# Changing the cost model that fixes the instruction order of a four-layer backbone, and the place of eight modulation slabs

**Profiler page.** The page is one execution under the profiler, slowest core; times in us unless marked ns, Lnnn a source line. Parts: engine busy times, 40 slices in busy tenths (PEclk is TensorE's granted clock), DMA queues, the critical chain, the costliest instruction groups (busy, mean ns, idle before and its releaser), DMA issues.

```text
span 3378.5 us, 49914 instructions; the slowest of 8 cores (3370.5 to 3378.5 us)
## 1 busy us (share of the span) xinstructions
PE 3005.6 (89%) x17840; PEld 1413.8 (42%) x18160; DVE 1796.6 (53%) x2689; ACT 1226.6 (36%) x1925; POOL 466.4 (14%) x438
## 2 busy tenths in 40 slices
PE   2785999999988787899999889999999788799996
PEld 1333455555443333455554334444444333244442
DVE  1552366666522675466564444566652275466666
ACT  3763611111632663211116665211125166311113
POOL 2101500000410121100004003100014002200000
PEclk9997999999998988999999999999999999899998
DMA  9218244433225644444522022354522663222202
GB/s 200 49 16 127 29 65 74 65 63 51 34 58 107 126 102 61 58 64 69 76 32 38 13 32 38 56 85 62 86 38 49 119 142 65 38 38 38 38 13 100
DMA packets 210768, 220.66 MB, mean 65 GB/s; under 512 B 12896, under 2 KB 183392, under 8 KB 210528
## 3 DMA queue, kind: packets, MB, share of 16 engines
q0 software_dynamic: 143136, 147.97, 30.4%
q1 hardware_dynamic: 67392, 69.47, 8.0%
HBM read 347.96 MB, written 17.40 MB: 108 GB/s over the span
## 4 chain that ended last, share of the span: by engine, by line
PE 76%; ACT 7%; DMA 5%; issue 4%; DVE 4%; POOL 3%; SPq 0%; ACTq 0%; DVEq 0%; POOLq 0%
PE ps L245 76%; ACT H L245 3%; POOL TMP L245 2%; ACT P L245 2%; DMA wr<-w_mod 2%; DMA g<-gscratch 1%; DVE yb L245 1%; DMA X<-xT 1%; DMA wr<-w_out 1%; DVE P L245 1%; ACT yb L245 1%; DVE outb L245 1%; ACT RST L245 1%; ACT L245 0%; SPq L245 0%
## 5 line engine op out<-in xcount | busy, mean ns | idle before, releaser
L245 PE MATMUL ps<-H,wr 128*128 128x512 bf16 (+1 forms) x6486 | 1399.5, 371 | 62.7 <-ACT H L245 39.2
L245 DVE SCALAR_TENSOR_TENSOR X<-ps,MODV,X 128x512 f32<-128x512 f32 (+1 forms) x1296 | 901.8, 718 | 234.5 <-PE ps L245 166.1
L245 PEld LDWEIGHTS ps<-H,wr 128*128 128x128 bf16 x6624 | 649.8, 99 | 774.6 <-issue 89.1
L245 PE MATMUL ps<-hid,wr 128*128 128x512 bf16 (+1 forms) x4513 | 960.0, 368 | 5.4 <-issue 0.2
L245 ACT ACTIVATE RB<-ps 128x512 f32<-128x512 f32 (+1 forms) x648 | 370.0, 572 | 1548.8 <-PE ps L245 1526.3
L245 DVE TENSOR_TENSOR hid<-RB 128x512 bf16<-128x512 f32 (+1 forms) x576 | 385.1, 670 | 717.7 <-ACT RB L245 717.2
L245 PEld LDWEIGHTS ps<-hid,wr 128*128 128x128 bf16 x4608 | 451.4, 98 | 491.1 <-issue 7.3
L245 POOL TENSOR_TENSOR TMP<-X,RST 128x512 f32<-128x512 f32 (+1 forms) x272 | 329.8, 1240 | 550.9 <-ACT RST L245 451.6
L245 ACT ACTIVATE H<-TMP,AB 128x512 bf16<-128x512 f32 (+1 forms) x296 | 225.6, 775 | 128.0 <-POOL TMP L245 106.7
L245 POOL DMA_DIRECT2D wr<-w x64 | 52.7, 824 | 1179.8 <-PE ps L245 1179.2
L245 ACT ACTIVATE P<-ps 128x512 bf16<-128x512 f32 x320 | 166.7, 608 | 64.5 <-PE ps L245 64.4
(11 more groups left out here) (81 smaller groups left out, 1361.4 us busy)
## 6 DMA issues: line engine op xcount, KB each, us to landing
wr<-w POOLq DMA_DIRECT2D x64, 1024.0 KB, 10.8
wr<-w_mod POOLq DMA_DIRECT2D x48, 1024.0 KB, 11.1
g<-gscratch SPq DMA_DIRECT2D x256, 135.0 KB, 3.7
wh<-pw POOLq DMA_DIRECT2D x22, 512.0 KB, 8.9
X<-xT SPq DMA_DIRECT2D x4, 2048.0 KB, 28.0
wr<-pw POOLq DMA_DIRECT2D x8, 1024.0 KB, 9.9
gscratch<-gst SPq DMA_DIRECT2D x64, 128.0 KB, 1.7
outT<-outb SPq DMA_DIRECT2D x4, 2048.0 KB, 7.1
```

Source lines behind the costliest of these rows:

```text
L245: ins = getattr(e, it[1])(*it[2], **it[3])
```

**Old kernel.**

| what | before |
|---|---|
| time, median of 3 runs | 3384.62 us (3383.82 to 3416.61) |
| profiled execution, time / span of its slowest core | 3380.08 us / 3378.5 us |
| spans of the cores | 3370.5 to 3378.5 us |
| TensorE busy (matmul) | 3005.6 us, 89% of the span |
| VectorE / ScalarE / GpSimd busy | 1796.6 / 1226.6 / 466.4 us |
| mean granted TensorE clock, slowest core | 0.959 |
| chain that ended last | PE 76%, ACT 7%, DMA 5%, issue 4%, DVE 4%, POOL 3% |

**Reference program.**

```python
for l in range(DEPTH):
    mod = silu(c) @ w_mod[l] + b_mod[l]
    sh1, sc1, g1, sh2, sc2, g2 = split(mod, 6)
    hx = modulate(rms_norm(x, norm1_g[l]), sh1, sc1)
    if l % 2 == 0:   # pooling | windowed GQA with context keys and sink
        out_x, out_c = even_mixer(hx, hc, ...)
    else:            # pointwise + GLU, depthwise conv 31, LayerNorm, swish, pointwise
        out_x = conformer_conv(hx, ...)
    x = x + g1 * out_x
    x = x + g2 * sq_relu_mlp(modulate(rms_norm(x, norm2_g[l]), sh2, sc2), mlp_w1[l], mlp_w2[l])
    ...              # the same for the context tokens while a later layer reads them
return rms_norm(x, final_g)
```

**Change tried.** The planner keeps, beside `wt` (when a region's last write is visible), `wo`, which is 0 where the writer was TensorE; a TensorE write to a region, and the question whether a region may be overwritten, go by `wo`. So the plan no longer charges a wait between matmuls that accumulate in one bank. Side tasks may be queued `LAG` = 1 us (5 us for SyncE) before their engine is free, the planned weight rate goes from 200 to 300 GB/s and that of SyncE's loads from 165 to 220 GB/s. The bank `pg` of the gated projection is held until it is read; K and Q of latent tiles of an even layer wait in the plan for the last ReLU of the MLP before. The eight late slabs of layer 0 go to priority 1, once the projection `U` of context block 16 is done.

```diff
--- before.py
+++ after.py
@@ -41,6 +41,7 @@
         self.wt = np.zeros((NQUAD, ngran), np.float64)
         self.rt = np.zeros((NQUAD, ngran), np.float64)
         self.owner = np.zeros((NQUAD, ngran), np.int32)
+        self.wo = np.zeros((NQUAD, ngran), np.float64)
 
 class Sched:
     MAXID = 72
@@ -134,7 +135,7 @@
                 r = s.lastr[:, q0:q1, a:b].max(axis=(1, 2))
                 np.maximum(need, w, out=need)
                 np.maximum(need, r, out=need)
-                t = max(t, s.wt[q0:q1, a:b].max(), s.rt[q0:q1, a:b].max())
+                t = max(t, (s.wo if eng.name == "pe" else s.wt)[q0:q1, a:b].max(), s.rt[q0:q1, a:b].max())
         for k in keys_r:
             for i, c, tt in self.keyw.get(k, ()):
                 need[i] = max(need[i], c)
@@ -156,7 +157,7 @@
             sp, q0, q1, iv, tid, nm = self.region(ap)
             s = self.ps if sp else self.sb
             for a, b in iv:
-                t = max(t, s.wt[q0:q1, a:b].max(), s.rt[q0:q1, a:b].max())
+                t = max(t, s.wo[q0:q1, a:b].max(), s.rt[q0:q1, a:b].max())
         return t
 
     def _waits(self, eng, need):
@@ -191,6 +192,7 @@
                 s.lastr[:, q0:q1, a:b] = 0
                 s.lastw[i, q0:q1, a:b] = cnt
                 s.wt[q0:q1, a:b] = t
+                s.wo[q0:q1, a:b] = 0.0 if who.name == "pe" else t
                 s.rt[q0:q1, a:b] = 0
                 s.owner[q0:q1, a:b] = tid
         for k in keys_r:
@@ -231,7 +233,7 @@
         start = max(q.free, t + 0.06)
         q.free = start + (0.5 if qn == "sp" else 0.9)
         if qn == "sp":
-            self.pipe = max(start + 2.0, self.pipe) + nbytes / 165e3
+            self.pipe = max(start + 2.0, self.pipe) + nbytes / 220e3
             self._rec(ch, ch.count, ins, outs, kr, kw, self.pipe + 0.5)
         else:
             self._rec(ch, ch.count, ins, outs, kr, kw, start + 2.5 + nbytes / 200e3)
@@ -340,7 +342,7 @@
                     continue
                 t = (ins() if callable(ins) else sd.ready(ins, ())) if ins else 0.0
                 e[4] = t
-            st = max(sd.E[eng].free, t)
+            st = max(sd.E[eng].free - (5.0 if eng == "sp" else LAG), t)
             if best is None or st < best[0]:
                 best = (st, i)
         return best
@@ -402,7 +404,8 @@
                 self.done.add(u.tok)
 
 SLACK = 0.8
-WRATE = 200e3
+LAG = 1.0
+WRATE = 300e3
 STALL = 0.25
 
 class Weights:
@@ -865,7 +868,7 @@
                         if hc == 3 and ti == tiles[-1][3]:
                             W.release(wh[("w1", e_)])
                     return Unit(f, needs=(("H", l, 1, ti),) + tuple(first), ins=[H[:, 7, t0:t0 + n]], nb=1,
-                                ok=lambda: ("w1", e_) in wh or W.room(2), wt=lambda: 0.0 if ("w1", e_) in wh else W.peek(8, 512))
+                                tok=("relu", l) if i == len(seq) - 1 and hc == 3 else None, ok=lambda: ("w1", e_) in wh or W.room(2), wt=lambda: 0.0 if ("w1", e_) in wh else W.peek(8, 512))
 
                 def s2(i, oc):
                     e_, (t0, n, s, ti) = seq[i]
@@ -958,7 +961,7 @@
                             wh[sx] = W.get(wsl(pw1[i2], sx * 512, (sx + 1) * 512), 8, 512)
                         sl = wh[sx][0]
                         cc = c % 2
-                        pg = bk.take()
+                        pg = bk.take(True)
                         for k in range(8):
                             mm(pg[:, 0:n], sl[:, k, 256 + cc * 128:384 + cc * 128], H[:, k, t0:t0 + n], k == 0, k == 7, k == 7)
                         pa = bk.take()
@@ -971,6 +974,7 @@
                         cnt["g"] += 1
                         ACT(sg_, pg[:, 0:n], AF.Tanh, scale=0.5)
                         STT(GST[gi][:, 0:n], sg_, 1.0, pa[:, 0:n], ALU.add, ALU.mult)
+                        bk.free(pg)
                         sd.dma("sp", ch_gst[gi], gd[c * 128:(c + 1) * 128, gcol[si]:gcol[si] + n], GST[gi][:, 0:n], ins=[GST[gi][:, 0:n]],
                                kw=[("g", l, c, si)], nbytes=n * 256)
                         key = ("g", l, c, si)
@@ -1094,6 +1098,7 @@
                 wh = {}
                 cnt = {"ub": 0, "rope": 0, "pp": 0, "pl": 0}
                 last = (("mlp", l - 1, 7, 3),) if l else ()
+                relu = (("relu", l - 1),) if l else ()
 
                 def anycp(out, in_):
                     if sd.E["act"].free < sd.E["dve"].free:
@@ -1163,7 +1168,7 @@
                             rope(pb, n, KT[:, t0:t0 + n], ("K", l, ti))
                         else:
                             anycp(KT[:, t0:t0 + n], pb[:, 0:n])
-                    return Unit(f, needs=(("H", l, 0, ti), ("pwt", l)), ins=[H[:, 7, t0:t0 + n]], nb=1, tok=("K", l, ti) if s else None,
+                    return Unit(f, needs=(("H", l, 0, ti), ("pwt", l)) + (relu if s == 0 else ()), ins=[H[:, 7, t0:t0 + n]], nb=1, tok=("K", l, ti) if s else None,
                                 ok=lambda: cnt["rope"] < 2 and ("kv" in wh or W.room(1)), wt=lambda: wwt("kv", 256))
 
                 def Vt(tile):
@@ -1204,7 +1209,7 @@
                     if qi >= 2:
                         pt = segs[qi - 2]
                         prev = (("sc", l, (pt[0] + pt[1]) // 128 - 1),)
-                    return Unit(f, needs=(("H", l, 0, ti),) + prev, ins=[H[:, 7, t0:t0 + n]], nb=1, tok=("Q", l, ti, c) if s else None,
+                    return Unit(f, needs=(("H", l, 0, ti),) + (relu if s == 0 else ()) + prev, ins=[H[:, 7, t0:t0 + n]], nb=1, tok=("Q", l, ti, c) if s else None,
                                 ok=lambda: cnt["rope"] < 2 and ("q" in wh or W.room(1)), wt=lambda: wwt("q", 512))
 
                 ublk = [sg[0] // 128 + j for sg in segs for j in range(sg[1] // 128)]
@@ -1391,8 +1396,8 @@
             QN = fl.stream(0)
             qm0 = fl.stream(1)
             modulation(0, (0, 4), qm0, lambda j: ())
-            qm1 = fl.stream(6.5)
-            modulation(0, (4, 12), qm1, lambda j: (("x", 3),))
+            qm1 = fl.stream(1)
+            modulation(0, (4, 12), qm1, lambda j: (("x", 3), ("U", 0, 16)))
             fl.later(load_rest, "sp", needs=(("mod", 0, 3),))
             fl.later(lambda: ab_finish(0, 0), "dve", ("ab", 0, 0), needs=(("mod", 0, 3),))
             fl.later(lambda: ab_finish(0, 1), "dve", ("ab", 0, 1), needs=(("mod", 0, 11),))
```

**Outcome.** The edit saved 4.9% of the run time.

The changed kernel takes 3217.61 us (median of 4 runs, 3213.8 to 3220.77) against 3384.23 us of the kernel before beside it: a ratio of 0.9508, with a 95% interval from 0.9489 to 0.9526. It is faster by 4.9%, about 167 us, and lies 27 us under the range of the prediction. In some executions of five of the eight kernels of this document, that of before among them, the cores of one die or of both ran 3 to 17% longer; every ratio here leaves those executions out.

The account below looks back on a forecast made before the run. TensorE was taken to bound the kernel, busy 3005.6 of 3378.5 us, with only idle time and the lower clock that goes with it to win. 3384.6 - 25 (slabs) - 50 (plan) = 3310 us, range 3245 to 3370.

Parts of the forecast that it names:

- 25 us for bringing the loads of eight modulation slabs under attention: Layer 0, 277 to 322 us: slabs queued in the mixer overlap attention; about 25 of 32 us idle time comes back.
- 50 us for a plan with a true matmul cost: Convolution layers and norms: more filling between dependent steps saves 50 us, a third of 152 us waits for ACT H, g, ysq.
- The premise: Accumulating matmuls: sixteen take 3.61 us, 0.23 us each; the old plan charged 0.216 plus 0.23 us wait, about twice that.
- The reading behind the 25 us: Layer 0, 277 to 322 us: TensorE busy 12.8 of 45 us, as eight slabs, then w_out, load with nothing else queued.
- The waits of the first four slabs: First four slabs: their waits, some 43 of the 60.5 us, were to stay.
- The feared return of waits behind the slabs: Moved slabs: the rest of 32 us idle time returns as waits of slabs following too closely while the input loads.
- The way to a slower kernel: TensorE arrives before slabs, g loads, norm pieces: 25 us stay lost, waits grow about 45 us, near 3430 us; chance 0.08.

**Why the prediction was too cautious.**

The prediction had two terms on 3384.6 us: 25 us for bringing the loads of eight modulation slabs under attention, and 50 us for a plan with a true matmul cost, a third of the 152 us that TensorE waited for normalised tiles, convolution inputs and squared values. It gave 3310 us; 3217.6 us were measured.

- **Main cause.** The true cost of accumulating matmuls in the plan carries most of the gain. With it alone (and the held bank and the wait for the last ReLU that it needs, which were not tried singly) the kernel took 3281.9 us (0.9693, 104 us); the whole change without it took 3352.8 us (0.9899), so it is worth some 132 of the 167 us within the whole (0.9899 less 0.9508, of 3384 us). The premise was right: in the trace after the change, 32 matmuls of 512 columns follow each other in 6.91 us (the starts of the two rows below), 0.216 us each, while the old plan charged 0.216 plus 0.23 us. The Trainium skill, "TensorE: Matmul & The Clock Gate", section "Back-to-back issue gap", gives N / 2.4 + 2.5 ns as the gap of an isolated matmul, 216 ns for 512 columns, and about 131 ns for a sustained stream of weight loads and matmuls; this stream, at a granted clock of 1.00, took the 216 ns.

```profile
408.04 7.07 PE L247 MATMUL ps<-H,wr 128*128 128x512 bf16 x32
414.95 7.07 PE L247 MATMUL ps<-hid,wr 128*128 128x512 bf16 x32
```

- **The step that failed: a third of three waits, 50 us, for the true cost.** The mechanism, a plan that kept ready work back, was right; the term was mis-sized, 104 us alone and some 132 us within the whole. It counted only the waits for normalised tiles, convolution inputs and squared values. With the true cost alone these fell from 152 to 110 us, near the 50 us taken, but the waits for VectorE's copy of the convolution's output rose from 15 to 45 us, and the gain came from waits that the term left out: those for masked probabilities of the attention fell from 28.2 to 4.8 us, and those for the weights of the slabs and of the output projection from 72 to 42 us. By stretches it gave, alone, 48 us from the start to the first MLP, 23 us in the second attention mixer and 23 us in the MLPs, but 8 us and -3 us around the convolutions, where the prediction looked for it. There it pays only together with side tasks queued early: taken out of the whole change, it costs 49 us around the first convolution and 5 us around the second.
- **Why the true cost acts at the start and in the attention.** The plan goes down to a lower stream only when the higher ones would stall TensorE in the plan: with chains planned at twice their length it seldom saw a stall, so ready work of lower streams stayed behind. In the kernel before, the late slabs ran after 277 us; with the true cost alone, and at the same low priority, four of them ran at 94, 112, 200 and 238 us without a wait for their loads. That the filling follows from this rule was read from the code; that the order and the waits change so was measured.
- **The term that was missing: side tasks queued early.** The prediction named them only among the risks. Without them the changed kernel takes 0.9729 of the time of before instead of 0.9508; by the median spans it is some 65 us more (3267.9 against 3203.2 us), or 72 us against the four cores of the whole change that kept the full clock (3196.2 us; the other four ran 159 us at a granted clock of 0.81). The stretches around the convolutions grow by 36 and 28 us and the end by 10 us; the second attention mixer shrinks by 9 us. Alone they gave 34 us. The program issues the stores and the loads of the convolution's input on SyncE in one order. Without early side tasks 27 stores went out over 91 us before the next load, and TensorE waited 15.6 us for it there (19.6 us in the other convolution mixer, after 32 stores over 111 us); with them at most ten stores stand in a row, and the longest such wait is 5.7 us. The shorter row is not enough by itself: early side tasks on the kernel before also gave rows of ten, and the longest wait for the convolution's input was 10.6 us, but such waits came to 67.8 us in all, against 35.8 us before. Whether it is the 5 us of SyncE or the 1 us of the other engines was not tried, and the waits for VectorE's copy of the convolution's output, 43.9 us without early side tasks and 15.9 us with them, were not followed to a cause.
- **The slabs: right alone, little in the sum.** Moved alone they gave 21 us (0.9937), close to the 25 us of the prediction. With the rest of the change the times cannot be told apart (0.9514 without the move, 0.9508 with it), because the true cost already brings their loads under the attention; on the cores that kept the full clock in the profiled executions the move is still worth some 8 us (median spans 3204.2 against 3196.2 us). The two terms of the sum were not independent, and adding them was wrong; it is hidden by the other term being far too small. The reading behind the 25 us was also off in part: of the eight slabs said to load while nothing else was queued, four had been loaded by then, and their 128 matmuls ran without a wait for a load, as the rows below show of the kernel before; the other four waited 17.6 us, and the output projection's weights 11.9 us.

```profile
281.02 3.30 PE L245 MATMUL ps<-SC,wr 128*128 128x2 bf16 x122
286.47 0.30 PE L245 MATMUL ps<-SC,wr 128*128 128x2 bf16 x6 [2.15 <-issue]
286.98 0.99 PE L245 MATMUL ps<-SC,wr 128*128 128x2 bf16 x32 [0.21 <-DMA wr<-w_mod]
```

- **What held.** The waits of the first four slabs, 43 us before, stay (24.5 + 5.2 + 6.4 + 5.0 = 41 us after). The feared return of waits behind the slabs was 3.71 us. The way to a slower kernel, optimistic rates that make TensorE arrive too early, did not happen: the waits for w_mod fell from 60.5 to 44.8 us. The higher rates alone were not run; by the ratios the true cost with slabs and rates (0.9729) is not better than the true cost alone (0.9693), and by the median spans of the profiled executions it is 8 us better (3267.9 against 3275.9 us).

Idle time is most of the difference: TensorE's listed waits fell by 139 us of the 161 us of the spans. What makes up the rest was not separated; the granted clock, 0.959 on average before and 0.966 after on the slowest cores, may have a share in it.

**What to carry to other kernels.**

Where a program orders instructions by a cost model, check first what the model charges the bottleneck engine against the trace: here a factor of two in it cost 132 us, and a hand placement worth 21 us alone was worth some 8 us once it was right. Before adding up the parts of such a change, ask whether one would do what another does (here true cost and slabs), or pays only with another (here true cost and early side tasks around the first convolution, 8 and 21 us alone, 52 us with the whole change). Where one engine issues loads and stores in one order, look at rows of stores ahead of a load that someone waits for.

**What the runs showed of the hardware.**

In the stretch from 84 to 250 us of the changed kernel the granted clock was 0.81 on cores 0, 1, 6 and 7 and 0.97 to 0.98 on the others. The windows of core 0 and of core 5 (length, busy PE, PEld, DVE, ACT, POOL, PEclk, DMA share, GB/s):

```profile
84.00:250.00 166.00, 151.34 (x1130) 66.29 (x1148) 88.07 (x145) 97.06 (x173) 20.26 (x19) 0.81 0.52 83
```

```profile
84.00:250.00 166.00, 150.22 (x1272) 67.77 (x1268) 94.33 (x154) 112.58 (x202) 20.85 (x20) 0.98 0.57 91
```

Core 5 did more in the same time (1268 against 1148 weight loads). On core 7 the clock reads 0.81 in each of the 10 us pieces from 110 to 190 us, with TensorE busy for some 9 us or more of each, and the trace's own records of the clock give 0.8125 on these four cores without a break for 159 us, from 104 us on. So it is a level of its own between 1.2 and 2.4 GHz (0.50 and 1.00) and no mean of the two. The four cores that had it began the first MLP at 373.5 to 374.8 us, against 353.7 to 355.5 us on the others, and are the slowest of that execution (3206.7 to 3217.8 us against 3188.9 to 3199.7 us), so the time measured for the changed kernel holds some 18 us of it. In its three other executions, which have no profile, two or four cores are again some 10 to 25 us longer, at a mean clock of 0.965 to 0.970 against 0.974 or more. With the slabs put back it was cores 2 and 3; the profiles of the other six kernels do not have it. The Trainium skill, "TensorE: Matmul & The Clock Gate", section "Seeing it yourself", describes a peak-current limit that takes the whole die to 13/16 of the clock, which is 0.81; here it was two cores of a die, not four. What set it off stays open.
